# The vector engine makes h2 right behind the layer norm, and TensorE turns it two heads sooner

### What is the reference?

```python
mod = (jax.nn.silu(c) @ w_mod + b_mod)[:, None, :]
sh1, sc1, gt1, sh2, sc2, gt2 = jnp.split(mod, 6, axis=-1)
h = x * (1 + sc1) + sh1
x = _layer_norm(DN_ALPHA * x + (1 + gt1) * _token_mixer(h, ...), ln1_g, ln1_b)   # 16 attention heads
h = x * (1 + sc2) + sh2                                                          # "h2" in the kernel
x = _layer_norm(DN_ALPHA * x + (1 + gt2) * _peer(h, ...), ln2_g, ln2_b)          # 128 gathered experts a token
```

### What was edited?

GpSimd's `tail` is gone. VectorE runs the two passes for h2 at the end of `layer_norm`. The transposition of h2 stands at head 12 in place of 14, and ScalarE's part of it at head 13 in place of 15. The load of `w_query` also waits until the stores of the last tile but one have landed.

```diff
-    M_AT, TURN_AT, MIX_AT, READ_AT, LN_AT, TAIL_AT, H2_AT = 2, 3, ((4, 5), (6, 7)), (6, 8), 9, 12, 14
+    M_AT, TURN_AT, MIX_AT, READ_AT, LN_AT, H2_AT = 2, 3, ((4, 5), (6, 7)), (6, 8), 9, 12
...
                 sp.wait_ge(side_rows.dotted, side_rows.dotted_done + DOWN + side_rows.row(0, tiles, 0))
+                sp.wait_ge(stored, 48 * tiles)
                 for lo, hi in ((0, 4), (6, 7)):
                     sp.dma_start(keep["w_in_a"][:, lo:hi, :], w_query[:, lo:hi, :]).then_inc(
                         keep["w_query_loaded"], 16)
...
-            def tail(j):
-
-                pool.wait_ge(const_in, CONSTS)
-                pool.wait_ge(x2_ready, j + 2)
-                pool.wait_ge(h2_turned, j + 1)
-                pool.wait_ge(stored, (j + 1) * 48)
-                chain.then(nc.gpsimd.tensor_tensor(h2[:], x2[:], rows[:, 2, :], ALU.mult))
-                chain.then(nc.gpsimd.tensor_tensor(h2[:], h2[:], rows[:, 1, :], ALU.add))
-                pool.sem_inc(h2_ready, 1)
...
-                    if not first and h == TAIL_AT:
-                        tail(i - 1)
...
                 newton(lr[:, 2:3], lr[:, 0:1], lr[:, 1:2], lr[:, 3:4])
-                nc.vector.scalar_tensor_tensor(out=x2[:], in0=x2[:], scalar=lr[:, 2:3], in1=ln[:, 1, :],
-                                               op0=ALU.mult, op1=ALU.add).then_inc(x2_ready, 1)
+                chain.then(nc.vector.scalar_tensor_tensor(out=x2[:], in0=x2[:], scalar=lr[:, 2:3], in1=ln[:, 1, :],
+                                                          op0=ALU.mult, op1=ALU.add))
+                dve.sem_inc(x2_ready, 1)
+                chain.then(nc.vector.tensor_tensor(h2[:], x2[:], rows[:, 2, :], ALU.mult))
+                nc.vector.tensor_tensor(h2[:], h2[:], rows[:, 1, :], ALU.add).then_inc(h2_ready, 1)
```

More of the change, by code:

```diff
@@ L788, in _ @@
                         keep["w_query_loaded"], 16)
-        @block.gpsimd
-        def _(pool):
-            chain = Chain(pool, keep["gpsimd_chain"])
-            def tail(j):
-                pool.wait_ge(const_in, CONSTS)
-                pool.wait_ge(x2_ready, j + 2)
-                pool.wait_ge(h2_turned, j + 1)
-                pool.wait_ge(stored, (j + 1) * 48)
-                chain.then(nc.gpsimd.tensor_tensor(h2[:], x2[:], rows[:, 2, :], ALU.mult))
-                chain.then(nc.gpsimd.tensor_tensor(h2[:], h2[:], rows[:, 1, :], ALU.add))
-                pool.sem_inc(h2_ready, 1)
[L804 to L816, removed]
-                    if not first and h == TAIL_AT:
-                        tail(i - 1)
-                chain.close()
-            if side:
@@ new lines, in attention, with _, body @@
+        if side:
+            @block.gpsimd
+            def _(pool):
+                chain = Chain(pool, keep["gpsimd_chain"])
+                def body(i, first, last):
+                    for h in range(HEADS):
+                        if h == 4:
+                            side_rows.take_down(pool, chain, 1, i)
+                            side_rows.take_up(pool, chain, 0, i)
+                        for k in rows_of(h):
+                            side_rows.gather_down(pool, io, h // 8, i, k)
+                        for k in rows_of(h) if not (first and h < 8) else ():
+                            side_rows.gather_up(pool, io, *chunk_before(i, h), k)
+                        if h == 12:
+                            side_rows.take_up(pool, chain, 1, i)
+                            if not last:
+                                side_rows.take_down(pool, chain, 0, i + 1)
+                    chain.close()
```

### Where does the old version spend its time?

The page is one execution under the profiler, slowest core; times in us unless marked ns, Lnnn a source line. Parts: engine busy times, 40 slices in busy tenths (PEclk is TensorE's granted clock), DMA queues, the critical chain, the costliest instruction groups (busy, mean ns, idle before and its releaser), DMA issues. The chain is left out here.

```text
span 4269.2 us, 36721 instructions
## 1 busy us (share of the span) xinstructions
PE 3365.6 (79%) x10454; PEld 1718.9 (40%) x10454; DVE 3043.4 (71%) x7016; ACT 800.7 (19%) x1604; POOL 2678.6 (63%) x2632
## 2 busy tenths in 40 slices
PE   6774995767767745888888888888888888888887
PEld 3453552445445422433333333433333333343333
DVE  1268676888888838777777777777777777777774
ACT  0331112444444411101011011111101101011100
POOL 0000565566666616777777777777777777777775
PEclk9887997888888867999999999999999999999999
DMA  9503798877777759999999999999999999999997
GB/s 351 204 35 137 249 320 315 312 278 271 281 275 288 284 208 372 420 420 416 419 416 415 419 414 413 412 416 410 419 413 412 418 414 414 416 416 415 413 410 317
DMA packets 429647, 1499.28 MB, mean 351 GB/s; under 512 B 47200, under 2 KB 67760, under 8 KB 427184
## 3 DMA queue, kind: packets, MB, share of 16 engines
q0 software_dynamic: 368640, 1342.34, 79.7%
q1 hardware_dynamic: 45432, 127.50, 7.8%
q10 hardware_dynamic: 15416, 27.58, 1.7%
HBM read 1463.91 MB, written 33.33 MB: 351 GB/s over the span
## 5 line engine op out<-in xcount | busy, mean ns | idle before, releaser
L1732 PE MATMUL e_acc<-e_up,e_diag 128*128 128x512 f32 x4096 | 1959.4, 625 | 321.6 <-DMA e_up<-in_up,e_idx 221.4
L1635 DVE CUSTOM_DVE_ANT_0 e_down<-e_down,e_h_ps 128x1024 f32<-128x1024 f32 x1024 | 1244.7, 1220 | 662.8 <-DMA e_down<-in_down,e_idx 660.9
L1732 PEld LDWEIGHTS e_acc<-e_up,e_diag 128*128 128x128 f32 x4096 | 767.0, 196 | 1473.0 <-issue 825.9
L1562 POOL DMA_INDIRECT e_up<-in_up,e_idx x1024 | 1004.9, 981 | 331.8 <-issue 268.7
L1562 POOL DMA_INDIRECT e_down<-in_down,e_idx x1024 | 990.7, 967 | 354.1 <-issue 238.2
L284 POOL DMA_INDIRECT w_in_a<-in_up,a_idx_up x192 | 216.9, 1130 | 262.8 <-DVE sums L315 212.7
L575 PE MATMUL p_acc<-w_in_a,p_h1t 128*128 128x512 f32 x640 | 282.1, 599 | 51.0 <-DVEq L493 47.7
L1168 PE MATMUL a_turn<-ident_sb,a_prob 128*128 128x128 f32 x784 | 146.1, 327 | 187.5 <-ACT a_prob_t L848 155.7
L1365 ACT ACTIVATE e_gate_e<-e_best,e_neg_b 128x16 f32<-128x16 f32 x64 | 19.7, 307 | 1456.6 <-DVEq L1418 1456.6
L276 POOL DMA_INDIRECT w_in_a<-in_down,a_idx_down x192 | 228.2, 1189 | 73.0 <-issue 52.5
L315 DVE SCALAR_TENSOR_TENSOR sums<-w_in_a,a_wgt,sums 128x1024 f32<-128x1024 f32 x192 | 253.1, 1318 | 12.1 <-DMA w_in_a<-in_up,a_idx_up 3.8
(11 more groups left out here) (212 smaller groups left out, 3317.7 us busy)
## 6 DMA issues: line engine op xcount, KB each, us to landing
wm<-in_w_mod SPq DMA_DIRECT2D x6, 4096.0 KB, 21.8
w_in_a<-in_w_in SPq DMA_DIRECT2D x4, 4096.0 KB, 19.0
e_down<-in_down,e_idx POOLq DMA_INDIRECT x1024, 9.5
e_up<-in_up,e_idx POOLq DMA_INDIRECT x1024, 9.5
w_in_a<-in_w_query SPq DMA_DIRECT2D x1, 8192.0 KB, 26.5
p_xt<-in_x_t SPq DMA_DIRECT2D x10, 512.0 KB, 3.5
scratch_qt<-p_qk_t ACTq DMA_DIRECT2D x10, 512.0 KB, 2.9
a_q_t<-scratch_qt SPq DMA_DIRECT2D x20, 256.0 KB, 6.5
```

The costliest lines, as they stand in the source:

```text
L1562: pool.indirect_dma_start(ring, None, table, bass.IndirectOffsetOnAxis(ap=index, axis=0)).then_inc(landed, 16)
L1635: nc.vector.tensor_tensor_reduce(row, row, h2_ps[:], 1.0, 0.0, ALU.mult, ALU.add, dots[n % 2][:, s:s + 1]).then_inc(dotted, 1)
L1732: mm = nc.tensor.matmul(acc[t % 2][:, c * 512:(c + 1) * 512], diag[n % 2][:, s, :], up[:, r % RING, c * 512:(c + 1) * 512], start=n % PH = ...
```

### How fast was the old version?

| what | value |
|---|---|
| time, median of 3 runs | 4273.23 us (4267.96 to 4277.36) |
| profiled execution, its own time | 4271.07 us |
| its span in the trace | 4269.2 us |
| granted TensorE clock, mean | 0.918 of full speed |
| busy: TensorE, VectorE, GpSimd, ScalarE | 79%, 71%, 63%, 19% of the span |
| 900 to 1100 us (two tiles of the sample's attention) | VectorE 169.15 us busy of 200, TensorE 139.55, GpSimd 123.72, ScalarE 92.82 |
| GpSimd's first pass for h2 (L800), 10 times | 2.35 to 3.26 us each, the first at 221.7 us, the last at 1556.8 us |

### Did it help?

Run time went down by 0.69%.

The changed kernel takes 4245.89 us (median of 4 runs, 4241.94 to 4249.36) where the kernel before took 4275.3 us in the same comparison (4267.96 to 4280.01). The ratio is 0.9931, with a 95% interval of 0.9919 to 0.9944: faster by about 29 us. The span of the profiled execution falls from 4269.2 to 4240.1 us.

The account below looks back on a forecast made before the run. VectorE was taken to set the pace in the sample's attention, busy about 85% of a tile of some 100 us. The terms -11 -4 -4 -7 +3 gave about -23 us, so 4250 us, between 4234 and 4266.

Parts of the forecast that it names:

- The wait for the store behind the last head: Behind the last head: ScalarE's 11.84 us wait for the transposed h2's store goes, everything up to the experts moves up; -11 us.
- The GELU waits in the tiles: Sample's attention: six other VectorE waits for ScalarE's GELU, 13.9 us together, perhaps halved by the move to head 13; -7 us.
- new stalls: Around head 13: TensorE stalls anew and may take back some 3 us; +3 us.
- The exchange of the passes: Sample's attention tiles: VectorE's two passes cost 2.5 us, two faster dot rows return 3.1 us; -4 us in the sum.
- The last h2: Last tile, before the experts: h2 costs 2.5 us in place of twice 3.26 us; -4 us.
- The way to the slower side: Dot rows stay slow, TensorE stops VectorE 3 us a tile, store still meets load: about 4313 us; chance of slower 0.05.

### Why was the prediction right, and which of its terms was not?

The forecast was 4250 us (4234 to 4266), a fall of some 23 us; measured were 4245.89 us, a fall of 29.4 us. The main cause is the transposition of h2 two heads sooner: of two kernels in which VectorE makes h2 and the load is not held, the one with the transposition at head 14 took 4274.28 us and the one with it at head 12 took 4248.17 us, 26.1 us less. With the transposition moved and the load held, but GpSimd still making h2, the kernel took 4247.93 us, ratio 0.9935 (0.9919 to 0.9952) to the kernel before; with VectorE making h2 and nothing else changed, 4274.28 us, ratio 0.9995 (0.9985 to 1.0004). The exchange of the engines, by which the change is named, gave nothing by itself that these runs can tell from zero.

That the total came within 4.1 us is in part luck. Behind the last head, in the tiles and at the last h2 the two traces differ by 16.6, 12.3 and 4.1 us, where the forecast had 11, 8 and 4; of its 8 us for the tiles, the 4 us for the exchange did not come at all. Against that, the stages ahead of the sample's attention took 4.8 us more, which no term had named.

**The wait for the store behind the last head, put at -11 us: right in its mechanism, too small.** The forecast was that ScalarE would no longer wait there for the store of the transposed h2, and that everything up to the experts would move up by as much. Before, the store of the transposed h2 was issued at 1501.92 us, 4 us behind a 5 MB load of `w_query`, and landed 18.7 us later; ScalarE stood 11.84 us for it before it could square the heads' output (for the merge), and VectorE stood 24.57 us for the GELU behind that, the activation that ScalarE puts between the dot rows and the add rows. With the transposition at head 12 the store is issued 7 us ahead of the load and lands in 7.0 us. The stretch from the last head's mask to VectorE's use of that GELU (the weights) fell from 30.81 to 14.25 us, by 16.6. The 4.7 us beyond the store's own wait are, by the timeline, ScalarE's and TensorE's h2 work, which stood in head 15 between the last scores and the heads' output; the run with VectorE's passes and the held load, but the transposition still at head 14, has them too: VectorE waits 16.14 us for the GELU there, of which 2.71 are the store and 8.02 are left in the whole change, so 5.4 us are that work. That the order of store and load is a cause of its own is shown by the kernel that has VectorE's passes, keeps the transposition at head 14 and holds the load: against VectorE's passes alone the wait for the store fell from 11.65 to 2.71 us, and the time by 9.5 us, from 4274.28 to 4264.83. With the transposition moved, leaving the hold out changed nothing (4248.17 us).

The forecast and the runs left one thing aside. The kernel counts the three stores of a tile on one semaphore, and the square waits for all three, though only the store of h2 reads the buffer that it writes. Before, that store was issued at 1501.01 us and landed 10.6 us later, at about 1511.6, when ScalarE had waited some 2.8 us of its 11.84. An estimate from these rows is that a count of its own for this store would have taken 9 us off the wait without any other change; that was not tried.

The Trainium skill, in "DMA: Bandwidth & Descriptors", section "Issuing engines are not separate DMA queues", says that transfers started by different engines run on the same 16 DMA engines and interleave. The trace agrees: a store of 512 KB issued by ScalarE took 18.7 us behind a load issued by the sync engine, and 7.0 us ahead of it.

**The GELU waits in the tiles, put at -7 us, with +3 us for new stalls: the sign was right, the size too small.** The forecast was that ScalarE's h2 work, moved out of the way of the GELU, would leave half of six waits of 2.3 us each. In each tile ScalarE's copy of the transposed h2, its scaling of x2 and the issue of three stores lay in head 15, just ahead of the GELU that VectorE needs at head 0. Before, the timeline of ScalarE in a middle tile was:

```profile
1088.86 1.01 ACT L853 COPY a_merged_t<-a_turn 128x1024 f32<-128x1024 f32 x1 [1.03 <-PE a_turn L1189]
1089.77 1.06 ACT L916 ACTIVATE a_x<-a_x 128x1024 f32<-128x1024 f32 x1
...
1091.95 0.43 ACTq L921 DMA_DIRECT2D scratch_h2t<-a_merged_t  x1
1092.83 1.28 ACT L290 ACT_TABLE_LOAD   x1 [1.99 <-issue]
1094.12 0.21 ACT L290 ACTIVATE a_acts<-a_dots 128x12 f32<-128x12 f32 x1
```

VectorE was done with its dot row at 1092.1 and waited 2.41 us for the result, which came at 1094.3; at head 2 it waited another 2.12 us for the root of the squares (the merge's norm), which ScalarE also computes and which comes behind the GELU in its order. With the h2 work at head 13, in the kernel after, the same GELU follows head 15 directly:

```profile
1088.97 0.31 ACT L845 ACTIVATE a_heads_out<-a_out,a_r_den 128x64 f32<-128x64 f32 x1
1089.38 1.28 ACT L290 ACT_TABLE_LOAD   x1
...
1090.67 0.21 ACT L290 ACTIVATE a_acts<-a_dots 128x12 f32<-128x12 f32 x1
```

and is ready before VectorE asks. In the six tiles 13.9 us of GELU waits and 12.2 us of waits for the root are gone. Not all of it stays: 10.8 us came back as waits for gathered up rows, which the GELU wait had covered (the first add row of a tile now waits for its gather 1.7 to 2.6 us in five of the six, and 2.1 us in the sixth with no cause in the trace), and 4.9 us as waits for TensorE's scores. A tile became 1.9 us shorter, 102.3 to 100.5 us, and 1.7 us shorter (100.65 us) where GpSimd still made h2. Over six tiles that is 11.2 and 10.1 us, where the forecast had 4 net for this term. It had named the GELU waits but halved them, and it overlooked the 12.2 us of the root, though they stood in the same list.

**The exchange of the passes, put at -4 us in the tiles: wrong.** The forecast was that VectorE sets the pace, so that the 2.5 us of its new passes in a tile and the 3.1 us that two slow dot rows would win back count in full. The two halves of this sum were read correctly. VectorE's passes take 1.22 and 1.23 us, and the two dot rows that took 2.19 and 3.37 us are back at 1.20 and 1.21, so VectorE should win 0.6 us a tile. With the passes alone the tiles were 0.4 us longer instead (102.7 against 102.3 us), because VectorE was not the only limit: over the stage its waits for TensorE's scores rose from 35.8 to 45.2 us and those for the GELU from 38.5 to 40.5, while those for the root fell from 12.2 to 8.2. The balance of one engine's busy time was not the gain here. Why the scores came later for VectorE was not tried.

**The last h2, put at -4 us: right in size.** The h2 of the last tile, which the experts wait for, was to cost 2.5 us on VectorE in place of twice 3.26 us on GpSimd. From the weights to the last transposition it took 34.2 us in place of 38.3; with the passes alone 34.5; with the move and the hold alone, where GpSimd still makes it, 37.6. With the passes alone the 3.8 us were lost elsewhere: 2 us in the tiles, and the prompt's stage looked some 2 us longer in each of the four profiles in which VectorE made h2 (408.3 to 409.3 us from its last layer norm to the first mask of the sample's attention, against 406.2 and 407.2 where GpSimd did). These are single profiles, so the last figure is an indication, and why the prompt's stage should lose was not tried.

**The way to the slower side did not come.** It needed dot rows that stay slow, a stall of 3 us at head 13 in every tile and a store that still meets the load. The rows became fast, VectorE's waits for scores rose by only 4.9 us in all, and the store was out before the load.

### What carries over to other kernels?

Before an elementwise pass is moved between engines, look at what else stands in the same slot: here the place of a side task in the order of heads was worth 26 to 27 us and the engine that runs it nothing that could be measured. A store that something waits for should be issued before a large load is started, or the load held until it has landed; here the first freed all of an 11.8 us wait, the second all but 2.7 us. And when a wait is taken out, read what it had covered, since about 16 of some 26 us of removed waits came back as waits for the next producer.

### What did the runs show of the hardware?

A GpSimd pass and a VectorE row that reads two SBUF tiles did not run side by side in these traces: whichever came second was held until the other had ended, and no longer. In the middle tile before, a dot row started at 1062.65 us while GpSimd's first pass ran until 1060.53 + 3.23 = 1063.76; adding the row's own 1.21 us gives 1064.97, and it ended at 1064.84. The next one started at 1064.77, the second pass ended at 1063.83 + 3.22 = 1067.05, adding 1.21 gives 1068.26, and it ended at 1068.14. In between, a mask of 1.22 us that reads its scores from PSUM ran beside the first pass at full speed (1061.43 us). The Trainium skill, in "SBUF — State Buffer", section "Who interferes with whom", says that a VectorE instruction with two SBUF inputs contends with a GpSimd instruction that reads SBUF, and that the later of the two blocks fully. These rows agree: both dot rows read two SBUF tiles, the mask only one.

The rows held the passes up as well. In the prompt's attention, where VectorE's instructions beside them were short (at most 256 elements a partition), all four passes took 2.34 to 2.35 us. Of the fourteen passes inside the sample's tiles, twelve began while a dot row or an add row was running and took 3.21 to 3.23 us; two began ahead of the row and took 2.35 and 2.36. The timeline of the kernel before has such a pass, 0.04 us ahead of a dot row that then took 3.40 us:

```profile
1468.07 2.35 POOL L800 TENSOR_TENSOR a_merged<-a_x,a_rows 128x1024 f32<-128x1024 f32 x1
...
1468.11 3.40 DVE L300 CUSTOM_DVE_ANT_0 w_in_a<-w_in_a 128x1024 f32<-128x1024 f32 x1
```

So a pass over 128x1024 float32 elements with two SBUF inputs takes 2.35 us on GpSimd when nothing holds it up and 1.22 to 1.23 us on VectorE, 1.9 times as long; the 3.2 us of the tiles hold a wait for VectorE's row.
